# Gate products of 64 rows, both gates side by side in one PSUM bank, from unit 8 on

## What was changed

From unit 8 on (24 of the 32 units) a gate product takes the 64 rows of one block, and its 128 output rows are the r gate of that block and, below it, the i gate. There are still four products of 512 columns a unit: block 0 and block 1 of position half 0 (in the banks that were r half 0 and r half 1), then both blocks of half 1. A tanh now covers the 64 channels of one gate in one block and one half, so each former call of 128x512 becomes two of 64x512 that read different banks and write the two row ranges of the same tile. The order of the calls on ScalarE stays. The compact weights `gw2` are copied once, in unit 0.

```diff
+    gw2 = sb("gw2", [128, 8, 2, 64], BF16)
...
+    def by_block(u):
+        return u >= 8
+    def tanhs(u):
+        return 2 * u + 2 * max(0, u - 8)
...
     def aux_free(h, kind, k):
...
+            if kb in "RI" and by_block(v // 2):
+                done = tanhs(v // 2) + 2 * "RI".index(kb) + v % 2 + 1
+                h.wait_ge(a_TR, done)
+                h.wait_ge(a_TI, done)
+                return abank(kind, k)
...
     def gate(h, u, gi, i):
...
+        if by_block(u):
+            rows = slice(i * 64, (i + 1) * 64)
+            h.wait_ge(v_gw, 3)
+            h.matmul(bank[b], lhsT=gw2[rows, u % 8, :, :], rhs=lUH[rows, half(gi)], start=True, stop=True).then_inc(
+                (e_R, e_I)[gi], 1)
+        else:
+            h.matmul(bank[b], lhsT=gw[:, gi, u % 8, :], rhs=lUH[:, half(i)], start=True, stop=True).then_inc(
+                (e_R, e_I)[gi], 1)
...
+    def tanh_blocks(h, u, gi, i):
+        for b in range(2):
+            rows, src = slice(b * 64, (b + 1) * 64), slice(gi * 64, (gi + 1) * 64)
+            h.wait_ge((e_R, e_I)[i], 2 * u + b + 1)
+            h.activation(out=(l3, l4)[gi][rows, half(i)], in_=bank[abank("RI"[i], 2 * u + b)][src, :], func=AF.Tanh,
+                         scale=0.5, bias=PAR[rows, u % 8, (P_BAH, P_BIH)[gi]:(P_BAH, P_BIH)[gi] + 1]).then_inc(
+                (a_TR, a_TI)[gi], 1)
...
     def tanh_r(h, u, i):                       # tanh_i likewise, with gate 1
...
+        if by_block(u):
+            tanh_blocks(h, u, 0, i)
+            return
...
     def mult(h, u):                            # decay and iu likewise
-        h.wait_ge(a_TR, 2 * u + 2)
+        h.wait_ge(a_TR, tanhs(u + 1))
...
     def spread_gates(h):
...
+        h.tensor_copy(out=gw2[:].rearrange("p c a e -> p a c e"),
+                      in_=gw_in[:].rearrange("p (a c) e -> p a c e", a=2)).then_inc(v_gw, 1)
```

More of the change, by code:

```diff
@@ L250, in load_r @@
         else:
-            h.wait_ge(v_gw, 2)
+            h.wait_ge(v_gw, 3)
         h.dma_start(out=buf[:], in_=x_d[g * 128:(g + 1) * 128, :]).then_inc(sr, 16)
@@ L448, in gate @@
         h.wait_ge(v_U, 4 * u + 4)
-        h.matmul(bank[b], lhsT=gw[:, gi, u % 8, :], rhs=lUH[:, half(i)], start=True, stop=True).then_inc(
-            (e_R, e_I)[gi], 1)
+        if by_block(u):
+            rows = slice(i * 64, (i + 1) * 64)
+            h.wait_ge(v_gw, 3)
+            h.matmul(bank[b], lhsT=gw2[rows, u % 8, :, :], rhs=lUH[rows, half(gi)], start=True, stop=True).then_inc(
[3 more added lines that the diff above has]
+                (e_R, e_I)[gi], 1)
     def norm_conv(h, u, i):
@@ L628, in silu_c @@
         h.activation(out=cSG[u % 2][:, half(i)], in_=pbank(u, "GC", i), func=AF.Silu).then_inc(a_SC, 1)
+    def tanh_blocks(h, u, gi, i):
[5 more added lines that the diff above has]
+                (a_TR, a_TI)[gi], 1)
     def tanh_r(h, u, i):
         n = 2 * u + i
-        h.wait_ge(e_R, n + 1)
         if u >= 1 and i == 0:
             h.wait_ge(v_H, u)
+        if by_block(u):
+            tanh_blocks(h, u, 0, i)
+            return
+        h.wait_ge(e_R, n + 1)
         h.activation(out=l3[:, half(i)], in_=bank[abank("R", n)], func=AF.Tanh, scale=0.5,
@@ L639, in tanh_i @@
         n = 2 * u + i
-        h.wait_ge(e_I, n + 1)
         if u >= 1 and i == 0:
             h.wait_ge(v_NL, u)
+        if by_block(u):
+            tanh_blocks(h, u, 1, i)
+            return
+        h.wait_ge(e_I, n + 1)
         h.activation(out=l4[:, half(i)], in_=bank[abank("I", n)], func=AF.Tanh, scale=0.5,
@@ L872, in iu @@
     def iu(h, u):
-        h.wait_ge(a_TI, 2 * u + 2)
+        h.wait_ge(a_TI, tanhs(u + 1))
         h.scalar_tensor_tensor(out=l4[:], in0=l4[:], scalar=1.0, in1=l2[u % 2][:], op0=ALU.add,
```

## The program it belongs to

```
uh = u.reshape(bsz, s, 16, 64)                       # u: causal conv of x_lru
r = sigmoid(einsum('bshd,hde->bshe', uh, w_a) + b_a)
i = sigmoid(einsum('bshd,hde->bshe', uh, w_i) + b_i)
log_a = 8.0 * r * log_sigmoid(lam)
a = exp(log_a);  mult = sqrt(-expm1(2.0 * log_a))
h_t = a_t * h_{t-1} + mult_t * (i_t * u_t)
```

## Baseline

| measure | value |
|---|---|
| time, median of 3 (lowest to highest) | 982.58 us (982.36 to 982.95) |
| profiled execution: its time, span of the slowest core | 983.54 us, 982.5 us |
| spans of the 8 cores | 980.1 to 982.5 us |
| TensorE matmul busy | 956.7 us (97%), 4468 |
| TensorE weight load busy | 434.2 us (44%) |
| VectorE busy | 758.8 us (77%) |
| ScalarE busy | 763.2 us (78%), 1053 |
| GpSimd busy | 136.7 us (14%) |
| granted TensorE clock, per core | 0.997 to 1.000 |
| share of the chain that ended last: TensorE, ScalarE, VectorE | 86%, 5%, 4% |

### Its profile

The page is one execution under the profiler, slowest core; times in us unless marked ns, Lnnn a source line. Parts: engine busy times, 40 slices in busy tenths (PEclk is TensorE's granted clock), DMA queues, the critical chain, the costliest instruction groups (busy, mean ns, idle before and its releaser), DMA issues.

```text
span 982.5 us, 16049 instructions; the slowest of 8 cores (980.1 to 982.5 us)
## 1 busy us (share of the span) xinstructions
PE 956.7 (97%) x4468; PEld 434.2 (44%) x4468; DVE 758.8 (77%) x772; ACT 763.2 (78%) x1053; POOL 136.7 (14%) x279
## 2 busy tenths in 40 slices
PE   5999999999999999999999999999999999999997
PEld 3434444444444444444444444444444444444443
DVE  4598889898877877877878877878877877877644
ACT  6699999999778778878778878778777778777522
POOL 2111111111111111111111111111000010000000
PEclk9999999999999999999999999999999999999999
DMA  8887677677455664455664455564344553230342
GB/s 219 143 151 136 122 125 127 127 145 149 88 110 110 138 136 101 105 117 109 133 137 108 104 120 103 129 118 86 71 91 87 107 108 82 73 83 22 121 159 107
DMA packets 47462, 113.14 MB, mean 115 GB/s; under 512 B 28177, under 2 KB 28305, under 8 KB 43538
## 3 DMA queue, kind: packets, MB, share of 16 engines
q0 software_dynamic: 7344, 54.79, 33.9%
q1 hardware_dynamic: 39314, 56.90, 20.0%
q10 hardware_dynamic: 720, 0.43, 0.2%
HBM read 143.83 MB, written 16.78 MB: 163 GB/s over the span
## 4 chain that ended last, share of the span: by engine, by line
PE 86%; ACT 5%; DVE 4%; issue 4%; DMA 1%; POOL 0%; ACTq 0%; DVEq 0%; SPq 0%; POOLq 0%
PE ps L414 57%; PE ps L491 22%; PE ps L449 3%; DVE cB L837 2%; PE ps L460 2%; PE ps L455 1%; DMA wbuf<-w_in_r 1%; ACT l L661 1%; ACT lUH L672 1%; ACT l L598 1%; DVE cA L823 1%; ACT l L608 1%; DVE cB L843 1%; PE ps L427 1%; DMA Y<-x 1%
## 5 line engine op out<-in xcount | busy, mean ns | idle before, releaser
L414 PE MATMUL ps<-xnT,wbuf 128*128 128x512 bf16 x3056 | 676.3, 379 | 0.4 <-DVE cB L843 0.4
L414 PEld LDWEIGHTS ps<-xnT,wbuf 128*128 128x128 bf16 x3056 | 297.3, 98 | 360.4 <-issue 5.9
L491 PE MATMUL ps<-wout,Y 128*128 128x512 bf16 x1024 | 229.0, 379 | 0.0
L491 PEld LDWEIGHTS ps<-wout,Y 128*128 128x128 bf16 x1024 | 100.2, 98 | 120.8 <-issue 0.6
L808 DVE SCALAR_TENSOR_TENSOR l<-l,PAR,l 128x1024 f32<-128x1024 f32 x96 | 123.0, 1281 | 11.3 <-ACT l L608 4.8
L934 DVE TENSOR_TENSOR xr<-ps,xr 128x512 f32<-128x512 f32 x56 | 38.5, 690 | 88.4 <-PE ps L491 88.4
L689 ACT ACTIVATE l<-ps,epsb 128x512 f32<-128x512 f32 x64 | 40.5, 683 | 72.1 <-PE ps L460 72.1
L837 DVE SCALAR_TENSOR_TENSOR cB<-cA,PAR,cB 128x1024 f32<-128x1024 f32 x64 | 82.1, 1283 | 12.5 <-POOL cA L336 8.9
L314 POOL TENSOR_TENSOR sto<-sto,mhalf 128x1 f32<-128x1 f32 x31 | 32.5, 1049 | 360.9 <-DVE sto L906 360.9
L888 DVE TENSOR_TENSOR_SCAN l<-l,HS 128x1024 f32<-128x1024 f32 x32 | 75.2, 2350 | 7.2 <-DVE l L880 7.2
L874 DVE SCALAR_TENSOR_TENSOR l<-l,l 128x1024 f32<-128x1024 f32 x32 | 39.2, 1225 | 41.5 <-ACT l L643 41.5
(11 more groups left out here) (86 smaller groups left out, 1017.5 us busy)
## 6 DMA issues: line engine op xcount, KB each, us to landing
wbuf<-w_in_r POOLq DMA_DIRECT2D x30, 1536.0 KB, 14.6
xin<-x SPq DMA_DIRECT2D x28, 512.0 KB, 4.5
xr<-x SPq DMA_DIRECT2D x28, 512.0 KB, 14.3
out<-xr SPq DMA_DIRECT2D x27, 512.0 KB, 2.7
Y<-x SPq DMA_DIRECT2D x8, 512.0 KB, 10.4
wout<-w_out_r POOLq DMA_DIRECT2D x8, 512.0 KB, 15.9
wbuf<-w_in_r POOLq DMA_DIRECT2D x12, 256.0 KB, 11.7
out<-xin SPq DMA_DIRECT2D x4, 512.0 KB, 2.7
```

What stands on the lines that cost most here:

```text
L414: last = h.matmul(b, lhsT=wbuf[s][:, kk, k, :], rhs=xnT[m % 2][:, k, half(i)], start=(k == 0), stop=(k == NK - 1))
L491: last = h.matmul(bank[b], lhsT=y_block(m, t, c), rhs=wout[:, c, half(i)], start=(c == 0), stop=(c == 15))
```

## On the chip

The kernel now needs 4.4% more time.

The changed kernel takes 1026.17 us (median of 4 runs, 1025.51 to 1026.47); the kernel before, on the same chip, 982.77 us. The ratio is 1.0435 (95% interval 1.0423 to 1.0448): 43 us slower, where 21 us were forecast.

What follows compares the result with a forecast made beforehand. TensorE was taken to bound the kernel; a 1.74 us chain shift against about 0.9 us of slack gave 0.9 us of waiting in each of 23 units, 21 us in all, so 1003.5 us, range 995 to 1009.

Steps and rivals of the forecast that it cites:

- any new wait is added to the end: TensorE's projections idle only 0.4 us in the whole span, so any new wait of TensorE lengthens the kernel.
- three of the four extra calls stand on the chain: On ScalarE, three extra tanh calls delay the i gate's product, then CC0 times XC0, which empties bank 2 for BB0.
- The step that failed: One more tanh call costs about 0.58 us of ScalarE, halved partitions not shortening it; three move the chain by 1.74 us.
- the rival in which a short call takes little more than half the time: Short tanh calls keep BB0's slack and products run side by side: 24 x 0.43 us saved, 972 us; chance of faster 0.07.
- the sum: Units 9 to 31, 23 units, each with 0.9 us of TensorE waiting: 21 us added, so 1003.5 us.
- the forecast number: The chain from the tanh calls to bank 2's release moves by 3 x 0.58 = 1.74 us.
- the forecast's 0.8 to 0.9: Slack between CC0 times XC0 ending at 526.27 and BB0 starting at 527.25 at the latest: 0.9 us or a little less.
- a saving in the gate products is swallowed: About 0.43 us a unit from side-by-side 64-row products brings nothing, since BB0's wait is measured from the norm products.
- later bank releases have room: The releases for BB0's and GC1's banks move by less than their room, so they add no wait.
- unit 8, the first with the new form, would be free of the wait: Unit 8 has no output square on ScalarE and more room, so only units 9 to 31 were counted.

## Review

### Why the prediction had the direction and the place, and half the size

CC, XC, BB and GL are groups of the projection, and a PSUM bank holds a result of TensorE until another engine has read it. The main cause of the loss: splitting each tanh of 128 channels into two of 64 lengthens the chain of ScalarE calls behind which VectorE's product of CC and XC empties the PSUM bank that projection BB0 needs, by 2.5 us a unit, where TensorE had about 0.74 us of room; TensorE waits, and a unit grows from 29.35 to 31.12 us, which in 23 units is 40.7 of the 43 us. Splitting the tanh calls alone, with the old products, took 1027.3 us, as long as the whole change (1026.2); the new products alone, with the values of r and i left mixed, took 979.9 us, against 984.0 us for the kernel before beside them. Moving VectorE's product out from behind the chain, with all the short calls kept, brought the time to 999.7 us.

- That TensorE bounds the kernel and that any new wait is added to the end: right. Idle time ahead of the projections rose from 0.4 to 43.8 us, the span by 42.6 us.
- That three of the four extra calls stand on the chain to the i gate's product, then CC0's, then bank 2 and BB0: right. The longest new wait of TensorE is the one for that product, 24 times, up to 1.2 us.
- The step that failed: one more call was priced at 0.58 us, the distance of two 128-channel calls, on the assumption that halving the partitions doesn't shorten a call. It hardly does (0.68 against 0.71 us), so the rival in which a short call takes little more than half the time falls; but it does away with the overlap: a 64-channel call starts about 0.02 us after the end of the short call before it, so that four take 2.81 us, about 0.71 us from start to start, and the SiLU between them loses its overlap too. From the first tanh call to the i gate's product it took 4.95 us instead of 2.44, so the chain moved by 2.51 us and not by 1.74. Three more calls at 0.71 are 2.1 us; the other 0.4 us are the overlap that the calls standing there before have lost.
- With that size put right, and a room a little smaller than forecast, the sum holds. Whole calls made twice, 0.57 us apart, moved the chain by 1.74 us, the forecast number, and took 1008.3 us. There a unit grew by 1.01 us, here by 1.77, and both times that is the shift less 0.73 or 0.74 us: this was the room, and not the forecast's 0.8 to 0.9. The traces show why: before, the product that empties the bank ended 0.89 us ahead of BB0's start, but TensorE starts only 0.15 us after such an end (764.00 to 764.15 us in a unit of the changed kernel), and the forecast left these 0.15 us out.
- That a saving in the gate products is swallowed: right. They save 0.22 us a unit when alone (29.13 us), yet the split calls take the same time with them as without them. Their size was put too high at 0.43: the two products of a half do run together (they start 3 to 4 ns apart), but the first of the four starts about 0.1 us late (5.28 us after the first of the 24 projection products ahead of it, against 5.18 before), and the next projection starts 0.54 us after it, 0.1 us more than two products of 0.215 us need. The Trainium skill, "TensorEngine Tiling (Array Packing)", Key Properties, says that a change of tiling mode drains TensorE; the trace agrees in kind, with a pause of 0.1 us on each side of the group, but no run here separates a drain from another cause of the pause.
- A wait ahead of CC1, for the SiLU of GL half 1 behind the first tanh calls, wasn't forecast (0.67 us of stall). It adds nothing here, because BB0 waits longer for something that doesn't depend on it (this is read from the order of the steps; the SiLU was not moved by itself); once BB0's wait was taken away it remained, and moving the SiLU ahead of the tanh calls took the time on from 999.7 to 994.7 us.
- That later bank releases have room: right for this kernel. In it TensorE waited for such a release only once, for 0.4 us, as in the kernel before. With both new waits taken away, the bank that the next unit's XC0 needs became the next limit, with 9.6 us of waiting in all.
- That unit 8, the first with the new form, would be free of the wait: wrong. From its gate products to those of unit 9 it took 31.5 us, against 29.5 before.

### What to carry to other kernels

Before packing small products to save TensorE time, count the calls that read them: a saving of 0.22 us a unit was paid with four more ScalarE calls. Here a call over half the partitions was hardly cheaper than a whole one (0.68 against 0.71 us), so the split by partitions about doubled the price of the reader. What such calls cost is read from the chain that frees the next bank and not from the engine's busy share; here ScalarE was at 82% and still held TensorE up, and moving one VectorE step that didn't need the calls gave 27 us back.

### What the runs showed of the hardware

A ScalarE call of 64 channels by 512 columns takes 0.67 to 0.69 us, hardly less than one of 128 channels (0.71 us in the mean). In a row of such calls none overlaps the next, nor does the 128-channel call behind it overlap the last: 0.70 to 0.71 us from start to start against 0.57 for 128-channel calls, also where source and destination are the same rows. The Trainium skill, "ScalarE: Activation LUTs", What ACT_TABLE_LOAD costs, gives an overlap of about 93 ns for back-to-back calls; the 128-channel calls here overlap by 0.14 us, the 64-channel ones not at all. It isn't so at every border: in one unit of the changed kernel the first short call starts at 757.23 us, before the SiLU ahead of it ends (756.75 + 0.59 = 757.34 us). Why the overlap is lost stays open; that rows are moved is ruled out, and other numbers of channels weren't tried.
